# The last two down pieces of each MLP tile by tile, and early squares for the prompt tile

## The diff under test

In the second half of each MLP the down pieces 4 and 5 are worked as before, a piece over all tiles. Pieces 6 and 7 are taken together and worked tile by tile: both pieces for tile 0, then for tile 1, then for tile 2. Both are dropped after that. In the attention layers, the squares of tile 2 for the MLP norm go to ScalarE in the last head pair, right behind the output projection of tile 2, into eight buffers of their own (in place of the staging buffers for keys and values); their sums go to TensorE at the start of the two remaining output projections. In the first matmuls of the attention and convolution layers a tick takes two follow-up jobs instead of one.

```diff
--- before.py
+++ after.py
@@ -310,23 +310,24 @@
 
     def norm_chunk(ctx, c, t, source, lag=3, over=None):
         l, k = ctx["nid"]
-        b = ctx["banks"][t]
         s = p.turn("sq")
         p.add("act", "squares", "sq", (l, k, c, t), s, source, over)
         p.n["sq_slot", s] = ("nsum", l, k, c, t)
-
-        def product():
-            n = ctx["cnt"][t]
-            ctx["cnt"][t] += 1
-            p.add("pe", "products", "nsum", (l, k, c, t), s, b, n, p.freed[b] if n == 0 else None)
-            if n == 7:
-                m = p.turn("rstd")
-                p.add("act", "rstd", "nln", (l, k, t), b, m)
-                p.add("act", "rstd", "rstd", (l, k, t), b, m)
-                p.n["rstd_slot", m] = ("rstd", l, k, t)
-                for cc in range(8):
-                    p.later.append((t, lambda cc=cc: norm_out(ctx, cc, t)))
-        p.late.append([lag, product])
+        p.late.append([lag, lambda: norm_sum(ctx, c, t, s)])
+
+    def norm_sum(ctx, c, t, s):
+        l, k = ctx["nid"]
+        b = ctx["banks"][t]
+        n = ctx["cnt"][t]
+        ctx["cnt"][t] += 1
+        p.add("pe", "products", "nsum", (l, k, c, t), s, b, n, p.freed[b] if n == 0 else None)
+        if n == 7:
+            m = p.turn("rstd")
+            p.add("act", "rstd", "nln", (l, k, t), b, m)
+            p.add("act", "rstd", "rstd", (l, k, t), b, m)
+            p.n["rstd_slot", m] = ("rstd", l, k, t)
+            for cc in range(8):
+                p.later.append((t, lambda cc=cc: norm_out(ctx, cc, t)))
 
     def norm_out(ctx, c, t):
         l, k = ctx["nid"]
@@ -378,7 +379,7 @@
             ctx = None
             if hf == 1:
                 ctx = norm_begin(l + 1, 0)
-            for j in range(hf * 4, hf * 4 + 4):
+            for j in range(hf * 4, hf * 4 + 4 - 2 * hf):
                 n = p.take_piece("down", l, j)
                 for t in range(NT):
                     for fc in range(2):
@@ -387,6 +388,15 @@
                         p.tick(3)
                 p.drop_piece(n)
                 ada_piece()
+        last = [p.take_piece("down", l, j) for j in (6, 7)]
+        for t in range(NT):
+            for j in (6, 7):
+                for fc in range(2):
+                    b = dense("down", l, j, fc, t, last[j - 6], at["hid", l, 7, 3, t])
+                    residual("down", l, j, fc, t, (j % 4) * 2 + fc, 40, b, ctx, 2)
+                    p.tick(3)
+        for n in last:
+            p.drop_piece(n)
 
     def attention_tables(l):
         i = l // 2
@@ -447,11 +457,15 @@
         def oprod(fch, t, lo=0, hi=8, ctx=None):
             def evac(b):
                 residual("o", l, fch // 4, fch % 4, t, fch, 16, b, ctx, 3)
+                if ctx is None:
+                    stored = [at["kv_store", p.n["stage"] - 1 - m] for m in range(4)]
+                    p.add("act", "squares", "sq_early", (l, fch), at["resid", "o", l, 0, fch, t], stored)
+                    at["sq", l, 1, fch, t] = at["sq_early", l, fch]
             return group("oprod", (l, fch, t), pieces["o", fch // 4], at["att_out", i, 7, 4 * t // 2 + 1], lo, hi, evac)
 
         def whole(part):
             part(0, 8)
-            p.tick()
+            p.tick(2)
 
         for t in range(NT):
             p.want_normed(t)
@@ -580,13 +594,11 @@
         finish(late_finish)
         p.held.difference_update(range(6))
         ctx = norm_begin(l, 1)
-        over = at["pv", i, 127]
-        n = 0
+        for fch in range(8):
+            p.late.append([2, lambda fch=fch: norm_sum(ctx, fch, 2, None)])
         for t in (0, 1):
             for fch in range(8):
                 oprod(fch, t, 0, 8, ctx)(0, 8)
-                if t == 0:
-                    norm_chunk(ctx, fch, 2, at["resid", "o", l, 0, fch, 2], 3, over)
                 p.tick(2)
         for j in range(2):
             p.drop_piece(pieces["o", j])
@@ -814,6 +826,7 @@
     qb = [cut(big, 49152 + 6144 * n, 3072, BF16) for n in range(2)]
     kb = [cut(big, 52224 + 6144 * n, 3072, BF16) for n in range(2)]
     stg = [cut(big, 61440 + 2048 * n, 2048, F32) for n in range(4)]
+    sq_early = [cut(big, 61440 + 1024 * n, 1024, BF16) for n in range(8)]
     ckT = cut(big, 69632, 4096, BF16).rearrange("p (c k) -> p c k", c=8)
     cvb = cut(big, 73728, 4096, BF16).rearrange("p (c f) -> p c f", c=2)
     pT = [cut(scr, 2048 * n, 2048, BF16).rearrange("p (h q) -> p h q", h=2) for n in range(3)]
@@ -881,7 +894,8 @@
                 w.wait_ge(*at["sel",])
                 if freed:
                     w.wait_ge(*freed)
-                e.matmul(ps[b], lhsT=ones_b[:, :], rhs=sq[s % 6][:, :],
+                squares = sq[s % 6] if s is not None else sq_early[key[2]]
+                e.matmul(ps[b], lhsT=ones_b[:, :], rhs=squares[:, :],
                          start=(n == 0), stop=(n == 7)).then_inc(sems["products"], 1)
             elif kind in ("proj", "vprod", "oprod"):
                 n, b, freed, ready, k0, k1 = job[2:]
@@ -1043,6 +1057,13 @@
                 if ("sq_slot", s - 6) in slot:
                     w.wait_ge(*at[slot["sq_slot", s - 6]])
                 e.activation(out=sq[s % 6][:, :], in_=xs(c, t), func=AF.Square).then_inc(sems["squares"], 1)
+            elif kind == "sq_early":
+                l, c = key
+                source, stored = job[2:]
+                w.wait_ge(*source)
+                for store in stored:
+                    w.wait_ge(*store)
+                e.activation(out=sq_early[c][:, :], in_=xs(c, 2), func=AF.Square).then_inc(sems["squares"], 1)
             elif kind == "nln":
                 l, k, t = key
                 b, m = job[2:]
@@ -1201,6 +1222,8 @@
                 l, k, c, t = key
                 b, m = job[2:]
                 w.wait_ge(*at["rstd", l, k, t])
+                if l % 2 == 0 and k == 1:
+                    w.wait_ge(*at["att_out", l // 2, 7, 3])
                 if ("nmul_slot", m - 3) in slot:
                     w.wait_ge(*at[slot["nmul_slot", m - 3]])
                 e.tensor_tensor(out=ntmp[m % 3][:, :], in0=xs(c, t), in1=ps[b],
```

## The computation

```python
for l in range(DEPTH):
    hp = modulate(rms_norm(xp, norm_g[l, 0]), sh1c, sc1c)
    hs = modulate(rms_norm(xs, norm_g[l, 0]), sh1, sc1)
    if l % N_MIXERS == 0:
        yp, kp, vp = na_context(hp, w_qkv[i], w_o[i])
        ys = na_latent(hs, cache_k[:, i], cache_v[:, i], w_qkv[i], w_o[i], rpb[i])
    else:
        yp, ys = conv_module(hp, ...), conv_module(hs, ...)
    xp, xs = xp + g1c * yp, xs + g1 * ys
    hp = modulate(rms_norm(xp, norm_g[l, 1]), sh2c, sc2c)
    hs = modulate(rms_norm(xs, norm_g[l, 1]), sh2, sc2)
    xp = xp + g2c * (square(relu(hp @ w_up[l])) @ w_down[l])
    xs = xs + g2 * (square(relu(hs @ w_up[l])) @ w_down[l])
y_prompt, y_sample = rms_norm(xp, final_g), rms_norm(xs, final_g)
```

## Where the time went without the edit

| | |
|---|---|
| time, three runs | 2750.45, 2853.2, 2985.36 us |
| profiled execution, its own time | 2752.1 us |
| its span, slowest core (all eight) | 2750.6 us (2731.5 to 2750.6) |
| TensorE busy | 2423.1 us, 88% |
| VectorE, ScalarE, GpSimd busy | 1152.6, 1014.2, 222.4 us |
| chain of work that ended last | TensorE 77%, ScalarE 7%, issue 6%, DMA 5%, VectorE 4% |
| mean granted TensorE clock, by core | 0.951 to 0.959 |

### Its profile

How to read it: one execution, slowest core, us unless ns; L and a number is a source line. 1 busy time by engine, 2 the same in 40 slices (tenths; PEclk the granted TensorE clock), 3 DMA queues, 4 the chain that set the end, 5 groups by cost and what they waited for, 6 DMA issues and landing times.

```text
span 2750.6 us, 42588 instructions; the slowest of 8 cores (2731.5 to 2750.6 us)
## 1 busy us (share of the span) xinstructions
PE 2423.1 (88%) x15952; PEld 1117.1 (41%) x15952; DVE 1152.6 (42%) x1726; ACT 1014.2 (37%) x1545; POOL 222.4 (8%) x309
## 2 busy tenths in 40 slices
PE   0677997999997967899999998799999897699997
PEld 0233443444443532344444444344444353244443
DVE  0345664323334645322326666432333464532333
ACT  0444675302233345311225666530223335530224
POOL 1111100000000021100002110000000002000000
PEclk9889998999998978899999999999999998899998
DMA  9344531445542202756623352155562220122322
GB/s 199 86 104 97 119 76 31 92 93 93 99 80 60 59 2 36 112 88 101 103 49 108 89 113 52 31 92 93 95 102 50 57 58 1 31 47 46 62 47 92
DMA packets 76472, 209.32 MB, mean 76 GB/s; under 512 B 6768, under 2 KB 17136, under 8 KB 76272
## 3 DMA queue, kind: packets, MB, share of 16 engines
q0 software_dynamic: 45488, 161.56, 34.7%
q1 hardware_dynamic: 30784, 45.03, 4.9%
HBM read 329.59 MB, written 31.46 MB: 131 GB/s over the span
## 4 chain that ended last, share of the span: by engine, by line
PE 77%; ACT 7%; issue 6%; DMA 5%; DVE 4%; SPq 1%; another core or an unknown queue 0%; ACTq 0%; DVEq 0%; POOL 0%; POOLq 0%
PE ps L862 53%; PE ps L907 11%; DMA ring<-wall 4%; PE ps L968 2%; PE ps L988 2%; PE ps L940 2%; ACT hTs L1074 2%; PE ps L884 1%; PE ps L971 1%; DVE scr L1249 1%; PE ps L874 1%; DVE scr L1206 1%; DVE xTs L1219 1%; SPq L1427 1%; ACT scr L1093 1%
## 5 line engine op out<-in xcount | busy, mean ns | idle before, releaser
L862 PE MATMUL ps<-hTs,ring 128*128 128x512 bf16 x4160 | 959.2, 392 | 123.4 <-ACT hTs L1074 102.4
L862 PE MATMUL ps<-big,ring 128*128 128x512 bf16 x3072 | 680.1, 379 | 0.0
L862 PEld LDWEIGHTS ps<-hTs,ring 128*128 128x128 bf16 x4160 | 414.7, 100 | 650.5 <-issue 197.6
L1083 ACT ACTIVATE big<-ps 128x512 f32<-128x512 f32 x384 | 228.9, 596 | 805.5 <-PE ps L862 801.1
L1219 DVE SCALAR_TENSOR_TENSOR xTs<-ps,mod,xTs 128x512 f32<-128x512 f32 x288 | 234.7, 818 | 591.1 <-PE ps L862 546.2
L1225 DVE TENSOR_TENSOR big<-big 128x512 bf16<-128x512 f32 x384 | 265.9, 693 | 486.5 <-ACT big L1083 486.5
L862 PEld LDWEIGHTS ps<-big,ring 128*128 128x128 bf16 x3072 | 299.3, 98 | 358.5
L1045 ACT ACTIVATE scr<-xTs 128x512 bf16<-128x512 f32 x216 | 131.5, 624 | 397.2 <-DVE xTs L1219 325.6
L1332 POOL DMA_DIRECT2D ring<-wall x140 | 100.3, 716 | 1873.9 <-PE ps L862 1290.3
L1249 DVE SCALAR_TENSOR_TENSOR scr<-ps,vecs_s,scr 128x512 f32<-128x512 f32 (+1 forms) x320 | 198.3, 664 | 57.1 <-PE ps L940 52.6
L907 PE MATMUL ps<-hTs,ring 128*128 128x512 bf16 x768 | 202.7, 389 | 15.5 <-ACT hTs L1074 14.5
(11 more groups left out here) (68 smaller groups left out, 1450.8 us busy)
## 6 DMA issues: line engine op xcount, KB each, us to landing
ring<-wall POOLq DMA_DIRECT2D x140, 1024.0 KB, 10.8
kTo<-big SPq DMA_DIRECT2D x48, 256.0 KB, 2.1
vo<-big SPq DMA_DIRECT2D x48, 256.0 KB, 2.1
scr<-tabs POOLq DMA_DIRECT2D x16, 736.0 KB, 8.5
scr<-big SPq DMA_DIRECT2D x128, 54.0 KB, 3.5
xTs<-xT SPq DMA_DIRECT2D x3, 2048.0 KB, 23.7
yT<-scr SPq DMA_DIRECT2D x24, 256.0 KB, 2.3
big<-ckT POOLq DMA_DIRECT2D x2, 512.0 KB, 34.7
```

Of the source, the lines that this page charges most:

```text
L862: ins = e.matmul(ps[b], lhsT=wv[:, kc, fc * fw:(fc + 1) * fw], rhs=src[:, kc, t * 512:(t + 1) * 512], start=(kc == 0), stop=(kc == nk - 1))
L1083: e.activation(out=relu_t[u % 3][:, :], in_=ps[b], func=AF.Relu).then_inc(sems["relu"], 1)
```

## Expected

TensorE was taken to bound the kernel, waiting at sub-layer entries for ScalarE's last scaling of a normed tile. The terms 38 + 36 + 3 - 10 = 67 us off 2752 gave 2685 us, range 2665 to 2722.

## Timing with the edit

New time over old: 0.9893, so faster.

The changed kernel takes 2723 us (the middle of five executions from 2719 to 2732 us), against 2745 to 2767 us for the kernel before. Slower executions, in which the cores of a die ran at a lower granted clock, are left out (2837 and 2987 us for the changed kernel). The ratio is 0.9893, with a 95% interval of 0.9863 to 0.9923: some 29 us less, where 67 were forecast.

What follows compares the result with a forecast made beforehand.

Steps and rivals of the forecast that it cites:

- 38 us at the two convolution entries: Entries into the convolution: 19 us off each, with down pieces 6 and 7 worked tile by tile.
- 36 at the two MLP entries behind attention: MLP entries behind attention: 18 us off each, as early squares hide two tiles' norms behind sixteen output projections.
- 3 in the tail: Kernel's end: 1.7 us between last sum and ScalarE's logarithm goes, plus a little in the stores, 3 us.
- 10 given back at layer 2's attention: Layer 2's attention: the value projection's load starts later, costing 10 us more in stall and slow matmuls.
- only tile 1's is left, worth a wait of 2 to 4 us: MLP entries behind attention: the other norms hide behind output projections; TensorE waits 2 to 4 us for tile 1's norm.
- the first wait, 6.37 us: MLP entry behind attention, before the change: the first of TensorE's two idle times, 6.37 and 10.81 us.
- a stall of 8 us: Layer 2's attention, first value projection: load lands 10.8 us after both down pieces drop, stalling 8 us instead of 1.02.
- The early squares cost nothing: Attention layers: tile 2's early squares are free, since ScalarE takes them while VectorE adds the bias.
- Inside the MLPs it never pauses: Inside the MLPs: TensorE, taken to bound the kernel, has no waits; it waits at the sub-layers' entries.
- The rival that was named: Three entries: paired loads land after 25 us or more, eating some 75 us, ending at 2760 us; no separate chance given.

Runs made afterwards that it cites:

- the execution of 5047 us: The changed kernel with nothing altered, in its first profiled execution, whose matmuls ran at half pace from end to end: 5047 us.

## Looking back

### Why the prediction was wrong: faster, but by 29 us and not by 67

The forecast was 2685 us (2665 to 2722), with a sum of 38 us at the two convolution entries, 36 at the two MLP entries behind attention, 3 in the tail, and 10 given back at layer 2's attention. The direction and the places it named were right. The sum failed mainly on one step, and smaller misses partly cancelled. By the stages of the slowest cores the change gained 9.6 us at the MLP entries, 29.6 at the convolution entries, 4.3 at the end and 6.2 in layer 0's first projections, and lost 10.6 in the down products of layers 0 and 2 and 13.0 at layer 2's attention: 26 of the 29 us.

**The step that failed: "only tile 1's is left, worth a wait of 2 to 4 us".** This was said of the MLP entries behind attention, of the wait for the norm of tile 1, the last tile that the up products reach. The forecast gave no working for the 2 to 4 us; it put a tile's norm at about 11 us, the engines' bare work of 1.4 us a chunk, which eight groups of matmuls of 1.7 us would cover. In the changed kernel that norm ran at 2.78 us a chunk, because relu, square, product and scaling stand on two in-order lists in such an order that each waits for the one before: ScalarE and VectorE took turns, with 1.49 us of standing still each. So TensorE's wait for that tile stayed at 10.81 us. Putting tile 2's squares earlier removed only the first wait, 6.37 us. Tile 2's norm now ends inside the output projections, and there it made a new wait of 2.82 us, for the bank of its sum, with slow matmuls behind. The two MLP entries gained 5.8 and 3.8 us in place of 18 each, which leaves 26 of the missing 38 us. Moving each scaling one place later on ScalarE's list, with the same instructions on the same engines, brought a chunk to 1.73 us, the wait to 4.00 us, the two entries to some 17 us less than before, and the kernel to 2679 us, a ratio of 0.9746 to before (0.9724 to 0.9768) against 0.9893. So the order of the two lists, with 2.78 us a chunk, is the main cause of the small gain, shown by undoing it. (The same edit gives the bank back one place later, and the 2.82 us wait went with it; the wait of 10.81 us is not for a bank.) The trace of before held the cause, in ScalarE's timeline between the two waits:

```profile
463.80 0.81 ACT L1074 ACTIVATE hTs<-scr,mod,coef 128x512 bf16<-128x512 f32 x1 [0.95 <-DVE scr L1206]
...
466.58 0.81 ACT L1074 ACTIVATE hTs<-scr,mod,coef 128x512 bf16<-128x512 f32 x1 [1.49 <-DVE scr L1206]
...
469.37 0.81 ACT L1074 ACTIVATE hTs<-scr,mod,coef 128x512 bf16<-128x512 f32 x1 [1.49 <-DVE scr L1206]
```

**The convolution entries: size and source off.** From the last down product to the first convolution the changed kernel took 47.0 and 46.4 us in place of 62.3 and 60.7. Of these 15 us, 4.0 at layer 2's end and 3.7 of 6.6 at layer 0's were given back inside the down product, where among the last tile's chunks a matmul waited 1.98 us (2.13 in layer 2) for a bank (one of the eight buffers that matmuls write into) that an earlier tile's norm had held, and ran slow behind it. That leaves 10 to 12 us each, not 19. And the forecast gave them to the new order of the down pieces, with no word on the faster ticks, that is two follow-up jobs in place of one behind each of the first matmul groups. With the faster ticks and early squares but the old order, these stages took 50.9 us each; with the new order alone 52.5 and 51.3. Either remedy alone does most of what both do: they are not to be added.

**The new order of the down pieces, the headline of the change, brings nothing here on top of the rest.** With it undone in all layers the kernel had a ratio of 0.9880 (0.9858 to 0.9901). Alone on the kernel before it had 0.9958 (0.9945 to 0.9972). The gains of the parts alone add to some 45 us; together they gave 29.

**The faster ticks in layer 0's first projections: not in the forecast at all.** They took 6 to 8 us off (44.9 to 38.7 us from the first projection to the first scores on the slowest core; all eight cores showed 44.9 to 47.9 before and 38.5 to 39.3 after).

**The attention entry of layer 2: the load right in kind and near in size, the ticks missed.** The value projection's load was said to leave a stall of 8 us, with 3 us of slow matmuls, 10 us more than before. The wait was 9.67 us (5.5 to 6.6 us on the other cores), and sixteen matmuls behind it took 5.54 us where 3.6 is the full pace. With layer 1's order put back alone that stage fell by 7.8 us. Another 5 us came from the faster ticks: with them and the old order everywhere the stage took 41.4 us against 36.1, with a wait of 2.27 us for a bank and slow matmuls behind it. The late load in layer 0's down product, 2.6 us, was not foreseen: piece 7's load went out only at 770.07 us, when piece 5 had been worked, since a piece of the modulation weights fills the third place of the ring there, and it is now needed one tile's turn after piece 6 begins and not three.

**The early squares cost nothing that shows, and the tail gave 4.3 us for 3.** Layer 2's attention took 233.6 us in both kernels, as the forecast said, and the last stage fell from 17.9 to 13.6 us. Layer 0's attention varies from core to core by more than such a cost (270 to 279 us before, 268 to 277 after).

**"Inside the MLPs it never pauses"** was not so of every layer. In the kernel before TensorE waited 4.70 us for a load inside layer 1's MLP (3.92 in the changed one). And the largest waits for scalings that the change did not aim at, 8.85 and 8.23 us at layer 1's MLP entry and as much at layer 3's, were not in the forecast's reading.

The rival that was named, loads landing so late that the kernel ends at 2760 us, did not come about: of the two loads issued together at 1427.60 us the first piece was there 12.6 us later, against a median of 11.1 us over the kernel. The chain of work of the changed kernel:

```profile
1427.60 12.57 DMA ring<-wall
1440.40 3.59 PE ps L921 x8
```

### What to carry to other kernels

When two in-order engines share a tail of work, add up the chain of one item through both lists and not the busy time of each. An idle time that repeats to the hundredth (1.49 us, chunk after chunk) in front of both of them is the sign, and moving one instruction a place later can be worth more than moving work about. The Trainium skill, "Perfetto Trace Analysis", § Optimization Strategy, says that the same gap repeating on the engine that should be saturated can mean too few buffers. Here the 1.49 us repeated on ScalarE and VectorE, 37% and 42% busy, and fell to 0.44 us or less with the buffers untouched, so the order of the lists is to be looked at too.

Before two remedies for one wait are priced as a sum, ask whether either alone removes it, and when a block of work is held back to give tiles an earlier end, count what its buffers would have loaded meanwhile.

### What the runs showed of the hardware

TensorE's clock can be at its lower level behind an idle time of 2 us, and need not be. Behind waits of 1.02 and 1.03 us eight matmuls took 1.89 us, the full pace. Behind the 1.98 us wait in the down product sixteen took 5.30 us where 3.62 is usual, so that this wait cost nearly twice its length, with a granted clock of 0.66 over these matmuls; yet behind the same 1.98 us at the kernel's end sixteen took 3.62 us, with a granted clock of 1.00. From 1426 to 1452 us of the changed kernel, with the 9.67 us wait, the granted clock was 0.80, and from 1450 to 1485 us of the kernel before it was 1.00 (columns: window, us, TensorE busy, granted clock, DMA share, GB/s; three windows of the changed kernel, then one of the kernel before).

```profile
815.50:820.50 5.00, 5.00 (x16) 0.66 0.00 0
2704.70:2708.20 3.50, 3.50 (x17) 1.00 0.54 200
1426.00:1452.00 26.00, 14.05 (x56) 0.80 0.59 112
```

```profile
1450.00:1485.00 35.00, 34.70 (x161) 1.00 0.46 136
```

The slow matmuls start 0.43 us apart and the others 0.216, the levels of 1.2 and 2.4 GHz. The Trainium skill, "TensorE: Matmul & The Clock Gate", § Part 1: The HAM clock gate (the "warmup" mystery), says that the throttled state is the default and activity releases it. The traces agree: the sixteen matmuls behind the 9.67 us wait took 5.54 us, and the next sixteen 3.61 us.

In the execution of 5047 us the 4160 matmuls of L875 on normed tiles kept TensorE busy for 1954.8 us against 941.7, a mean of 679 ns against 388, while the granted clock read 1.000 on all eight cores. Its cause is not known.
